# A last LayerNorm that shares six of its tiles with GpSimd, and moves two tiles in one transfer

## The chip, the cores and the metric

The kernel runs on one core of a Trainium2 chip. The metric is device time in microseconds (us) for one launch, as the median of several runs. Beside it stands one execution that the hardware profiler recorded; all rows of the trace come from that one.

## The reference, cut to what matters

One layer of a decoder trunk over 2112 tokens of width 1024 (2048 of a prompt, 64 of a sample group): a mixer (attention and a short convolution), a norm, a mixture of 64 experts, and a last norm. The change is about the last step:

```python
def _layer_norm(x, g, b):
    mu = jnp.mean(x32, axis=-1, keepdims=True)
    var = jnp.mean(jnp.square(x32 - mu), axis=-1, keepdims=True)
    y = (x32 - mu) * lax.rsqrt(var + LN_EPS)
    return (y * g + b)
...
xp = _layer_norm(ALPHA * xp + _moe(xp, ...), ln2_g[l], ln2_b[l])
```

Besides y, the layer returns the new window of keys and values and the last two rows of the gated convolution input (`conv_p`, `conv_s`).

## The kernel before, in words

Four stages follow one another: `stage_mixer`, `stage_dense` (output projection, first norm, router, shared expert), `stage_experts` and `stage_norm`. Each is a block in which every engine runs its own list of instructions, with semaphores between them, and each ends in a barrier of all engines.

The experts have added their outputs into the DRAM tensor `acc_d` (2176 rows of 1024 floats), one row for each token. `stage_norm` takes it in 17 tiles of 128 rows by 1024 columns (512 KB each). Tile i lives in SBUF in a place of its own: the first five (`NORM_FIRST`) in `t_first`, the others in `t_rest`. All work on a tile is in place, so nothing waits for a free buffer.

- SyncE issues the loads. Three (`NORM_FLIGHT`) are issued at the end of `stage_experts` (L1613). In `stage_norm`, load i is issued when load i-3 has landed (L1948). From round 6 (`AHEAD`) on, each round also holds the store of tile i-6 (L1951), which waits for that tile's finish. All of this is one queue in program order.
- ScalarE makes the statistics of a tile (`statistics`): a copy that sums the row (L1963), the negated mean (L1965), a squaring pass that sums again (L1967), and the root (L1969). For the tiles in `ON_DVE`, which are 0 and 8, VectorE makes mean and variance itself (`variance`: two batch-norm instructions at L1986 and one that joins them at L1988), and ScalarE only takes the root (L1974).
- VectorE goes through the tiles in order. For each it waits for the statistics, then centres (L1996, or L1993 for a tile of its own statistics): (t + minus) * g in one pass. Then it takes the reciprocal of the root (L2006), drains, and finishes (L1999): t * rstd + b in one pass. With that the tile may be stored. The statistics of tile i+2, where it is one of VectorE's, stand between the reciprocal and the drain of tile i.
- GpSimd and TensorE do nothing in `stage_norm`.

Both passes of VectorE are `scalar_tensor_tensor` with two tensors from SBUF: the tile, and `lg` or `lb`, the weight and bias rows that were broadcast to all partitions.

At the end of `stage_mixer`, SyncE waits for `s_kept`, stores `conv_p` and `conv_s` (L301, L302), stores the last tile of the mixer's output, and waits for all of it to land. GpSimd has made the two small tiles just before (L355, L357) and then has nothing left.

Of the kernel before, what the change touches and what calls it, by code (L numbers as in the profile page):

```python
# [21 lines left out]
ACT = mybir.ActivationFunctionType  # L22
ALU = mybir.AluOpType
AX_X = mybir.AxisListType.X

P = 128
D = 1024
# [25 lines left out]
OVMAX = 64  # L53
OVP = OVMAX // 2
MORE = NE + 2 * OVMAX
NORM_FIRST, NORM_FLIGHT = 5, 3

# [60 lines left out]
class Phase:  # L120
# [11 lines left out]
    def sem(self, name):  # L132
        return self.ctx.enter_context(self.nc.semaphore(f"{self.name}_{name}"))
# [14 lines left out]
def stage_mixer(nc, io, ss, s_wout):  # L148
    with ExitStack() as ctx:
# [48 lines left out]
        spr2 = lambda kv: q_raw[:, 2 * kv:2 * kv + 2, 0:SK]  # L198
        spT = lambda q: q_raw[:, 4 + q, 0:5 * P].rearrange("p (b r) -> p b r", b=5)

        s_const, s_zero, s_samp, s_tail = sem("const"), sem("zero"), sem("sample_loaded"), sem("tail_out")
        s_passed = sem("passed")
        s_x, s_xh, s_xl, s_tab = sem("x_loaded"), sem("x_hi"), sem("x_lo"), sem("rope_loaded")
        s_qkv, s_copied, s_rope, s_kvst, s_shift = sem("qkv"), sem("qkv_copied"), sem("roped"), sem("kv_stored"), sem("shifted")
# [7 lines left out]
        s_halo, s_bt, s_conv = sem("halo"), sem("b_T"), sem("conv")  # L212
        s_cvsq, s_cvcat, s_cvst = sem("conv_squared"), sem("conv_cat"), sem("conv_stored")
        s_folded, s_ss, s_sse = sem("squares_folded"), sem("sumsq"), sem("sumsq_saved")
        s_regroup, s_sprob, s_st, s_sT, s_spv = sem("sample_q"), sem("sample_probs"), sem("sample_T"), sem("sample_T_copied"), sem("sample_pv")
        s_state, s_kept = sem("state_stored"), sem("state_kept")
        s_front, s_front_hi = sem("dense_front_loaded"), sem("dense_front_hi")

        pieces = [(io["w_qkv"][:, k:k + 2], q_raw[:, k:k + 2, :], qh[:, k:k + 2, :], ql[:, k:k + 2, :]) for k in range(0, KC, 2)]
# [26 lines left out]
        @block.sync  # L246
        def _(sp):
            def load_x(i):
                sp.dma_start(xr[:], io["xT"][bass.ds(i, 1)].rearrange("o p k t -> (o p) k t")).then_inc(s_x, 16)

            def load_rope(i):
                sp.dma_start(rope[:], io["rope"][bass.ds(i, 1)].rearrange("o p c -> (o p) c")).then_inc(s_tab, 16)

            def load_w(first, end):
                for n in range(first, end):
                    src, loaded, hi, lo = pieces[n]
                    sp.dma_start(loaded, src).then_inc(s_raw[n], 16)

            def step(i, k):
                if not (isinstance(i, int) and i == LAST):  # L260
                    hold(sp, s_xl, i + 1, s_passed)
                    load_x(i + 1)
                hold(sp, s_rope, i + 1, s_passed)
                if not (isinstance(i, int) and i == LAST):
                    load_rope(i + 1)
                sp.dma_start(io["kv_all"][bass.ds(i, 1), :, 0].rearrange("o p c -> (o p) c"),
                             qk[:, 8:10, :].rearrange("p h d -> p (h d)")).then_inc(s_kvst, 16)
                sp.dma_start(io["kv_all"][bass.ds(i, 1), :, 1].rearrange("o p c -> (o p) c"),
                             vv[:, 2, :]).then_inc(s_kvst, 16)
                if isinstance(i, int) and i == LAST:  # L270
                    for dst, src in sample_in:
                        sp.dma_start(dst, src).then_inc(s_samp, 16)
                if isinstance(i, int) and i == LAST:
                    for half, (done, sent) in enumerate(((s_u, s_wout[0]), (s_c, s_wout[1]))):
                        hold(sp, done, TILES, s_passed)
                        sp.dma_start(w_out_raw[:, half * 4:half * 4 + 4], io["w_out"][:, half * 4:half * 4 + 4]).then_inc(sent, 16)
                if not (isinstance(i, int) and i == 0):
                    store(i - 1)

            def store(i):  # L280
                hold(sp, s_cvcat, i + 1, s_passed)
                sp.dma_start(io["cat"][bass.ds(i, 1), :, GQ:KC].rearrange("o p k t -> (o p) k t"), cv[:]).then_inc(s_cvst, 16)
                hold(sp, s_cat, i + 1, s_passed)
                sp.dma_start(io["cat"][bass.ds(i, 1), :, 0:GQ].rearrange("o p k t -> (o p) k t"), cat[:]).then_inc(s_catst, 16)

            load_x(0)
            load_w(0, N_QKV)
            load_rope(0)
            load_w(N_QKV, len(pieces))
            steps(step)  # L290
            steady(sp, step)
            step(LAST, 0)
            sp.wait_ge(s_b, TILES)
            sp.wait_ge(s_cvst, 16)
            sp.wait_ge(s_catst, 16)
            sp.dma_start(cat0, io["cat"][0]).then_inc(s_front, 16)
            sp.dma_start(x0, io["x_rows"][0:P]).then_inc(s_front, 16)
            sp.dma_start(ln_g, io["ln1_g"].partition_broadcast(P)).then_inc(s_front, 16)
            sp.dma_start(ln_b, io["ln1_b"].partition_broadcast(P)).then_inc(s_front, 16)
            sp.wait_ge(s_kept, 2)  # L300
            sp.dma_start(io["conv_p"], state_p[:]).then_inc(s_state, 16)  # L301
            sp.dma_start(io["conv_s"], state_s[:]).then_inc(s_state, 16)  # L302
            store(LAST)
            sp.wait_ge(s_front, 64)
            sp.wait_ge(s_state, 32)
            sp.wait_ge(s_cvst, 16 * TILES)
            sp.wait_ge(s_catst, 16 * TILES)
            sp.wait_ge(s_kvst, 32 * TILES)

        @block.gpsimd  # L310
        def _(pool):
# [43 lines left out]
            nc.gpsimd.tensor_copy(state_p[:], gated[:, :, 0:2]).then_inc(s_kept, 1)  # L355
            pool.wait_ge(s_gT, TILES)
            nc.gpsimd.tensor_copy(state_s[:], gs[:, :, :, DEC_S:DEC_S + 2]).then_inc(s_kept, 1)  # L357
            pool.wait_ge(s_tail, 32)

        @block.scalar  # L360
        def _(act):
# [128 lines left out]
            for half in range(2):  # L490
                for g in range(GQ):
                    A(qTs(half).rearrange("p (b g t) -> p g b t", b=4, g=GQ)[:, g],
                      qT[:, g, half * 32:half * 32 + 32].rearrange("p (b t) -> p b t", b=4), ACT.Copy)
            act.drain().then_inc(s_regroup, 1)
            for kv in range(KVH):
                act.wait_ge(s_max, 2 * LAST + kv + 1)
                for half in range(2):
# [198 lines left out]
        def _(pe):  # L696
# [159 lines left out]
                                 start=False, stop=True).then_inc(s_spv, 1)  # L856

            pe.wait_ge(s_samp, SAMPLE_IN)
            pe.wait_ge(s_regroup, 1)
            pe.wait_ge(s_pT1, LAST)  # L860
            sample_scores(0)
            project_b(LAST, 0, lambda: sum_squares(LAST - 1))
# [650 lines left out]
def stage_experts(nc, io, ov, raw, ent, s_ent, s_w, s_norm):  # L1513
    PAIRS = NE // 2
    with ExitStack() as ctx:
# [69 lines left out]
        def _(sp):  # L1585
# [23 lines left out]
            sp.dma_start(ln_g[:], io["ln2_g"].partition_broadcast(P)).then_inc(s_norm[0], 16)  # L1609
            sp.dma_start(ln_b[:], io["ln2_b"].partition_broadcast(P)).then_inc(s_norm[0], 16)  # L1610
            hold(sp, s_add, 32 * e, s_sp_passed)
            for i in range(NORM_FLIGHT):
                sp.dma_start(t_first[:, i], io["acc_d"][i * P:(i + 1) * P]).then_inc(s_norm[1 + i % NORM_FLIGHT], 16)  # L1613

        @block.gpsimd
        def _(pool):
# [299 lines left out]

def stage_norm(nc, io, first, s_norm):
    FLIGHT, AHEAD = NORM_FLIGHT, 6  # L1920
    t_first, lg, lb = first
    with ExitStack() as ctx:
        ph = Phase(nc, ctx, "ln")
        sb, sem = ph.sb, ph.sem
        t_rest = sb("t", [P, TILES - NORM_FIRST, D])
        sb("place_of_first_and_g", [P, 6 * D])
        t = lambda i: t_first[:, i] if i < NORM_FIRST else t_rest[:, i - NORM_FIRST]
        st, mv = sb("st", [P, TILES, 2, 6]), sb("mv", [P, TILES, 2])
        total, minus, square = sb("total", [P, TILES]), sb("minus", [P, TILES]), sb("square", [P, TILES])
        eps = sb("eps", [P, 1])  # L1930
# [3 lines left out]
        sb("place_of_b", [P, 2 * D])  # L1934
        s_const, s_t, s_st = s_norm[0], s_norm[1:], sem("stored")
        s_var, s_std, s_out = sem("eps_or_var"), sem("std"), sem("out")
        ON_DVE = (0, 8)
        block = ctx.enter_context(nc.Block())

        def loaded(eng, i):  # L1940
            eng.wait_ge(s_t[i % FLIGHT], 16 * (i // FLIGHT + 1))

        @block.sync
        def _(sp):
            for i in range(TILES + AHEAD):
                if FLIGHT <= i < TILES:
                    loaded(sp, i - FLIGHT)
                    sp.dma_start(t(i), io["acc_d"][i * P:(i + 1) * P]).then_inc(s_t[i % FLIGHT], 16)  # L1948
                if i >= AHEAD:
                    sp.wait_ge(s_out, i - AHEAD + 1)  # L1950
                    sp.dma_start(io["y"][(i - AHEAD) * P:(i - AHEAD + 1) * P], t(i - AHEAD)).then_inc(s_st, 16)  # L1951
            sp.wait_ge(s_st, 16 * TILES)

        @block.scalar
        def _(act):
# [3 lines left out]
            act.drain()  # L1959

            def statistics(i):
                loaded(act, i)
                A(scratch[:, 0], t(i), ACT.Copy, accum_out=total[:, i:i + 1])  # L1963
                act.drain()  # L1964
                A(minus[:, i:i + 1], total[:, i:i + 1], ACT.Copy, scale=-1.0 / D)  # L1965
                act.drain()  # L1966
                A(scratch[:, 1], t(i), ACT.Square, bias=minus[:, i:i + 1], accum_out=square[:, i:i + 1])  # L1967
                act.drain()  # L1968
                A(std[:, i:i + 1], square[:, i:i + 1], ACT.Sqrt, bias=eps[:, 0:1], scale=1.0 / D).then_inc(s_std, 1)  # L1969

            for i in range(TILES):
                if i in ON_DVE:
# [6 lines left out]
        def _(dve):  # L1979
# [8 lines left out]
                V.bn_aggr(mv[:, i, :], st[:, i]).then_inc(s_var, 1)  # L1988

            def centre(i):  # L1990
                if i in ON_DVE:
                    dve.wait_ge(s_var, ON_DVE.index(i) + 2)
                    V.scalar_tensor_tensor(t(i), t(i), mv[:, i, 0:1], lg[:], ALU.subtract, ALU.mult)  # L1993
                else:
                    dve.wait_ge(s_std, i + 1)
                    V.scalar_tensor_tensor(t(i), t(i), minus[:, i:i + 1], lg[:], ALU.add, ALU.mult)  # L1996

            def finish(i):
                V.scalar_tensor_tensor(t(i), t(i), rstd[:, i:i + 1], lb[:], ALU.mult, ALU.add).then_inc(s_out, 1)  # L1999

            variance(0)
            dve.wait_ge(s_const, 32)
            for i in range(TILES):
                centre(i)
                dve.wait_ge(s_std, i + 1)
                V.reciprocal(rstd[:, i:i + 1], std[:, i:i + 1])  # L2006
                if i + 2 in ON_DVE:
                    variance(i + 2)
                dve.drain()  # L2009
                finish(i)  # L2010


def build(nc, io):
# [79 lines left out]
```

## Time and profile before

| | us |
|---|---|
| median of 3 runs | 2188.52 (2188.01 to 2193.3) |
| profiled execution, its own time | 2189.05 |
| its span in the trace | 2187.3 |
| end of the experts' last scatter to end of the span | about 57 |
| VectorE busy from 2130.00 to the end | 46.92 |
| ScalarE busy in the same stretch | 43.65 |
| GpSimd and TensorE busy in it | 0.00 |

The span runs from the first to the last instruction that the profiler recorded; the execution's own time is 1.75 us longer. Busy times say how long an engine had an instruction in it. What they don't say is which engine the others waited for: that is read from the timeline. The whole change but two small stores lies in the last 57 us.

### The profile page before, as it was taken

Reading aid. Unit: us, or ns where it says so; the run is one execution under the profiler, and the core shown is the slowest. Engines: PE = TensorE matmul, PEld = TensorE weight load, DVE = VectorE, ACT = ScalarE, POOL = GpSimd, SP = SyncE. Lnnn points to the kernel's source line nnn. Section 1 sums busy time; section 2 is a strip of 40 time slices with the busy share of each in tenths; the row PEclk is TensorE's granted clock in tenths of the full one; section 3 lists DMA queues with packets and bytes.
Section 4 is the critical chain, followed back from the end, with each engine's and each line's share of the span. In section 5 each row is a group of like instructions: output and inputs, shape, how many; then the busy total and the mean of one; then the engine's idle time right before and its main releaser. Section 6 shows DMA issues by size and latency. Waiting matters only on the chain. (4 is left out here: it accounts for less than half of the span.)

```text
span 2187.3 us, 36501 instructions
## 1 busy us (share of the span) xinstructions
PE 2059.7 (94%) x11572; PEld 1744.8 (80%) x11572; DVE 1429.8 (65%) x2732; ACT 1205.8 (55%) x2123; POOL 572.4 (26%) x659
## 2 busy tenths in 40 slices
PE   6999999999889999996999999999999999999970
PEld 5777777877678888874898998998998888888860
DVE  5454444444567877776777777777777777777738
ACT  4443443433533333323677777777767777776647
POOL 1111111111112323233333333333333333333320
PEclk9999999999999999997999999999999999999995
DMA  6011011011452323245799999999999999999958
GB/s 230 30 37 44 29 36 44 29 36 34 163 201 78 115 77 115 77 160 197 224 281 303 276 290 301 275 290 300 285 279 286 292 293 295 292 288 284 285 108 316
DMA packets 115435, 414.34 MB, mean 189 GB/s; under 512 B 35409, under 2 KB 40017, under 8 KB 89457
## 3 DMA queue, kind: packets, MB, share of 16 engines
q1 hardware_dynamic: 77488, 290.54, 36.1%
q0 software_dynamic: 37872, 122.90, 24.8%
q8 instruction: 36, 0.59, 0.1%
q14 instruction: 39, 0.31, 0.0%
HBM read 317.17 MB, written 98.38 MB: 190 GB/s over the span
## 5 line engine op out<-in xcount | busy, mean ns | idle before, releaser
L1865 PE MATMUL ex_psU<-ex_xs,ex_guh 128*128 128x384 f32 (+5 forms) x2016 | 621.5, 372 | 2.4 <-DVE ex_xs L1793 2.4
L1867 PE MATMUL ex_psU<-ex_xs,ex_gul 128*128 128x192 f32 (+5 forms) x2016 | 523.4, 260 | 0.0
L1865 PEld LDWEIGHTS ex_psU<-ex_xs,ex_guh 128*128 128x128 f32 x2016 | 379.0, 188 | 34.6 <-DVE ex_xs L1793 2.8
L1867 PEld LDWEIGHTS ex_psU<-ex_xs,ex_gul 128*128 128x128 f32 x2016 | 384.8, 191 | 2.5
L1630 POOL DMA_INDIRECT acc_d<-ex_y,ex_rows x128 | 198.8, 1553 | 401.6 <-ACT ex_y L1708 388.9
L1647 POOL DMA_INDIRECT ex_xg<-h_d,entries x128 | 144.9, 1132 | 347.9 <-issue 217.8
L1843 PE MATMUL ex_psY<-ex_dnh,ex_hdh 128*128 128x512 f32 x508 | 209.7, 413 | 2.1 <-issue 1.1
L1845 PE MATMUL ex_psY<-ex_dnh,ex_hdl 128*128 128x512 f32 x508 | 199.9, 394 | 0.0
L1844 PE MATMUL ex_psY<-ex_dnl,ex_hdh 128*128 128x512 f32 x508 | 198.8, 391 | 0.0
L1708 ACT ACTIVATE ex_y<-ex_psY,ex_use 128x512 f32<-128x512 f32 x254 | 169.0, 679 | 27.7 <-PE ex_psY L1845 27.3
L1770 DVE TENSOR_TENSOR ex_gu<-ex_psU,ex_lo 128x384 f32<-128x384 f32 (+5 forms) x128 | 77.3, 604 | 151.2 <-ACT ex_lo L1670 151.1
L1793 DVE TENSOR_TENSOR ex_xs<-ex_psX,ex_xs 128x512 fp32r<-128x512 f32 (+5 forms) x125 | 130.7, 1046 | 61.7 <-ACT ex_xs L1698 60.0
L715 PE MATMUL mi_psG<-mi_gh,mi_xh 128*128 128x512 f32 x408 | 168.9, 414 | 2.1 <-DVE mi_gl L537 2.1
L1788 DVE TENSOR_TENSOR ex_gul<-mi_g_raw,ex_guh 128x1024 fp32r<-128x1024 f32 x128 | 155.9, 1220 | 13.7 <-ACT ex_guh L1691 13.6
L1788 DVE TENSOR_TENSOR ex_gul<-mi_g_place,ex_guh 128x1024 fp32r<-128x1024 f32 x128 | 155.9, 1220 | 8.5 <-ACT ex_guh L1691 8.5
L715 PE MATMUL mi_psG<-mi_gl,mi_xh 128*128 128x512 f32 x408 | 160.6, 394 | 0.0
L715 PE MATMUL mi_psG<-mi_gh,mi_xl 128*128 128x512 f32 x408 | 160.4, 393 | 0.0
L1670 ACT ACTIVATE ex_lo<-ex_psU 128x384 f32<-128x384 f32 (+5 forms) x128 | 66.9, 523 | 159.4 <-PE ex_psU L1867 159.0
L1691 ACT ACTIVATE ex_guh<-mi_g_raw 128x1024 fp32r<-128x1024 f32 x128 | 134.0, 1049 | 16.3 <-PEq L888 16.3
L1851 PE MATMUL ex_psX<-ex_ident,ex_xg 128*128 128x128 f32 x1008 | 131.4, 273 | 12.2 <-DMA ex_xg<-h_d,entries 12.2
L1691 ACT ACTIVATE ex_guh<-mi_g_place 128x1024 fp32r<-128x1024 f32 x128 | 134.0, 1049 | 0.0
L1851 PEld LDWEIGHTS ex_psX<-ex_ident,ex_xg 128*128 128x128 f32 x1008 | 115.8, 141 | 21.2 <-DMA ex_xg<-h_d,entries 12.3
(398 smaller groups left out, 4186.5 us busy)
## 6 DMA issues: line engine op xcount, KB each, us to landing
mi_g_raw<-w_experts SPq DMA_DIRECT2D x96, 1024.0 KB, 8.4
mi_g_place<-w_experts SPq DMA_DIRECT2D x96, 1024.0 KB, 9.0
mi_xr<-xT SPq DMA_DIRECT2D x17, 512.0 KB, 3.7
acc_d<-de_acc SPq DMA_DIRECT2D x17, 512.0 KB, 3.0
h_d<-de_h POOLq DMA_DIRECT2D x17, 512.0 KB, 6.8
de_cr<-cat SPq DMA_DIRECT2D x16, 512.0 KB, 5.8
de_xr<-x_rows SPq DMA_DIRECT2D x16, 512.0 KB, 5.0
mi_g_raw<-w_conv SPq DMA_DIRECT2D x6, 1024.0 KB, 25.0
```

What stands on the lines that cost most here:

```text
L715: last = nc.tensor.matmul(psG[:, (k + j) % 2, :], a[:, k, kc, :], b[:, j, kc, :], start=(kc == 0 and n == 0), stop=(kc == KC - 1 and n == 2))
L1630: nc.gpsimd.indirect_dma_start(out=io["acc_d"], out_offset=bass.IndirectOffsetOnAxis(ap=rows[0:r, 2 * b + t:2 * b + t + 1].bitcast(U32), a ...
L1647: nc.gpsimd.indirect_dma_start(out=xg[0:r, k, :], out_offset=None, in_=io["h_d"], in_offset=bass.IndirectOffsetOnAxis(ap=ent[0:r, k, 0:1]. ...
L1691: A(hi, src, ACT.Copy).then_inc(s_round, 1)
L1708: A(y[0:r, k, half * 512:(half + 1) * 512], sums(u)[0:r], ACT.Copy, scale=use[0:r, k, 1:2].bitcast(F32)).then_inc(s_y, 1)
L1788: V.tensor_tensor(lo, src, hi.bitcast(F32), ALU.subtract).then_inc(s_split, 1)
L1843: nc.tensor.matmul(out, lh, rh, start=start, stop=False)
L1844: nc.tensor.matmul(out, lh, rl, start=False, stop=False)
L1845: return nc.tensor.matmul(out, ll, rh, start=False, stop=stop)
L1851: last = nc.tensor.transpose(rows_T(p, t)[:, kc * P:(kc + 1) * P], xg[:, 2 * b + t, kc * P:(kc + 1) * P], ident[:])
L1865: nc.tensor.matmul(psU[:, f, half, 0:2 * n].rearrange("p (s n) -> p s n", s=2), guh[:, b, kc, c0:c0 + P], rows_split(e)[:, kc, :, 0:n], st ...
L1867: last = nc.tensor.matmul(psU[:, f, half, 0:n], gul[:, b, kc, c0:c0 + P], rows_split(e)[:, kc, 0, 0:n], start=False, stop=(kc == KC - 1))
```

## The change

- In `stage_norm`, the tiles `ON_POOL` = 1, 3, 6, 8, 11, 13 are finished on GpSimd. VectorE still centres them and takes the reciprocal. Then its drain raises `s_centred`, and GpSimd multiplies the tile by rstd (`tensor_scalar`), drains, and adds b (`tensor_tensor`), both in place.
- `ON_DVE` becomes 0, 5, 10, 14: three tiles after the first have their statistics on VectorE instead of one.
- Loads and stores go by groups (`norm_group`): tile 0 alone, then seven pairs (1 and 2, ... 13 and 14), then 15 and 16 alone. In a pair, partition p holds rows 2p and 2p+1 of the pair's 256 rows, 8 KB that lie side by side in DRAM. Three groups (five tiles) are issued before the stage, and the store of group n-4 stands in round n of SyncE's list.
- The last tile is handled as 64 rows in place of 128.
- In `stage_mixer`, the stores of `conv_p` and `conv_s` move from SyncE's queue to the end of GpSimd's list. Some semaphores are merged or renamed.

```diff
-NORM_FIRST, NORM_FLIGHT = 5, 3
+NORM_FIRST, NORM_FLIGHT, NORM_GROUPS = 5, 3, 10
...
-            sp.wait_ge(s_kept, 2)
-            sp.dma_start(io["conv_p"], state_p[:]).then_inc(s_state, 16)
-            sp.dma_start(io["conv_s"], state_s[:]).then_inc(s_state, 16)
             store(LAST)
             sp.wait_ge(s_front, 64)
-            sp.wait_ge(s_state, 32)
...
-            pool.wait_ge(s_tail, 32)
+            pool.wait_ge(s_kept, 2)
+            pool.dma_start(io["conv_p"], state_p[:]).then_inc(s_tail, 16)
+            pool.dma_start(io["conv_s"], state_s[:]).then_inc(s_tail, 16)
+            pool.wait_ge(s_tail, 64)
...
-            for i in range(NORM_FLIGHT):
-                sp.dma_start(t_first[:, i], io["acc_d"][i * P:(i + 1) * P]).then_inc(s_norm[1 + i % NORM_FLIGHT], 16)
+            for n in range(NORM_FLIGHT):
+                sp.dma_start(t_first[:, norm_group(n)[0]:norm_group(n)[-1] + 1], norm_rows(io["acc_d"], n)).then_inc(s_norm[1 + n], 16)
...
+def norm_group(n):
+    return range(1) if n == 0 else range(2 * n - 1, 2 * n + 1) if n < NORM_GROUPS - 2 else range(n + 7, n + 8)
+
+def norm_rows(dram, n):
+    first, last = norm_group(n)[0], norm_group(n)[-1]
+    rows = dram[first * P:min((last + 1) * P, T)]
+    return rows.rearrange("(p j) d -> p j d", j=len(norm_group(n)))
...
-        ON_DVE = (0, 8)
+        ON_DVE, ON_POOL = (0, 5, 10, 14), (1, 3, 6, 8, 11, 13)
...
-            for i in range(TILES + AHEAD):
-                if FLIGHT <= i < TILES:
-                    loaded(sp, i - FLIGHT)
-                    sp.dma_start(t(i), io["acc_d"][i * P:(i + 1) * P]).then_inc(s_t[i % FLIGHT], 16)
-                if i >= AHEAD:
-                    sp.wait_ge(s_out, i - AHEAD + 1)
-                    sp.dma_start(io["y"][(i - AHEAD) * P:(i - AHEAD + 1) * P], t(i - AHEAD)).then_inc(s_st, 16)
-            sp.wait_ge(s_st, 16 * TILES)
+            for n in range(NORM_GROUPS + AHEAD):
+                if FLIGHT <= n < NORM_GROUPS:
+                    loaded(sp, norm_group(n - FLIGHT)[0])
+                    sp.dma_start(group_at(n), norm_rows(io["acc_d"], n)).then_inc(s_t[n % FLIGHT], 16)
+                if n >= AHEAD:
+                    for i in norm_group(n - AHEAD):
+                        finished(sp, i)
+                    sp.dma_start(norm_rows(io["y"], n - AHEAD), group_at(n - AHEAD)).then_inc(s_st, 16)
+            sp.wait_ge(s_st, 16 * NORM_GROUPS)
+
+        @block.gpsimd
+        def _(pool):
+            for n, i in enumerate(ON_POOL):
+                pool.wait_ge(s_centred, n + 1)
+                nc.gpsimd.tensor_scalar(t(i), t(i), of(rstd, i), None, ALU.mult)
+                pool.drain()
+                nc.gpsimd.tensor_tensor(t(i), t(i), lb[:], ALU.add).then_inc(s_out_pool, 1)
...
                 if i + 2 in ON_DVE:
                     variance(i + 2)
-                dve.drain()
-                finish(i)
+                if i in ON_POOL:
+                    dve.drain().then_inc(s_centred, 1)
+                else:
+                    dve.drain()
+                    finish(i)
```

## Rows read from the trace of the kernel before

**Rows 1.** Stretches: length, busy us (PE, PEld, DVE, ACT, POOL), PE clock, DMA share, GB/s.
```profile
2142.00:2154.00 12.00, 0.00 (x0) 0.00 (x0) 10.64 (x13) 11.18 (x25) 0.00 (x0) 0.50 1.02 409
...
2172.00:2187.30 15.30, 0.00 (x0) 0.00 (x0) 11.94 (x15) 8.23 (x18) 0.00 (x0) 0.50 0.52 209
```

**Rows 2.** Timeline, first part of the norm: start, duration, instruction, idle time before it.
```profile
2138.92 1.28 DVE L1996 SCALAR_TENSOR_TENSOR ex_t_first<-ex_t_first,ln_minus,ex_ln_g 128x1024 f32<-128x1024 f32 x1 [0.50 <-ACT ln_std L1969]
...
2141.57 0.29 ACT L1969 ACTIVATE ln_std<-ln_square,ln_eps 128x1 f32<-128x1 f32 x1
...
2144.55 0.29 ACT L1969 ACTIVATE ln_std<-ln_square,ln_eps 128x1 f32<-128x1 f32 x1
```

**Rows 3.** Timeline, last part of the norm.
```profile
2180.40 1.28 DVE L1999 SCALAR_TENSOR_TENSOR ln_t<-ln_t,ln_rstd,ex_ln_b 128x1024 f32<-128x1024 f32 x1
...
2181.60 1.28 DVE L1996 SCALAR_TENSOR_TENSOR ln_t<-ln_t,ln_minus,ex_ln_g 128x1024 f32<-128x1024 f32 x1
...
2183.03 1.28 DVE L1999 SCALAR_TENSOR_TENSOR ln_t<-ln_t,ln_rstd,ex_ln_b 128x1024 f32<-128x1024 f32 x1
```

**Rows 4.** Timeline, tile 7 with the statistics of tile 8 on VectorE.
```profile
2153.82 1.28 DVE L1996 SCALAR_TENSOR_TENSOR ln_t<-ln_t,ln_minus,ex_ln_g 128x1024 f32<-128x1024 f32 x1 [0.26 <-ACT ln_std L1969]
...
2156.74 1.28 DVE L1999 SCALAR_TENSOR_TENSOR ln_t<-ln_t,ln_rstd,ex_ln_b 128x1024 f32<-128x1024 f32 x1
```

**Rows 5.** VectorE's waits in the norm: total us, times, longest.
```profile
DVE ex_t_first L1996 <- ACT ln_std L1969: 1.3, 4, 0.5
DVE ln_t L1996 <- ACT ln_std L1969: 0.5, 2, 0.3
```

**Rows 6.** Timeline, ScalarE's start on tile 1, and SyncE's load after the third landed.
```profile
2135.80 1.04 ACT L1963 ACTIVATE ln_scratch<-ex_t_first 128x1024 f32<-128x1024 f32 x1
2136.60 2.22 SPq L1948 DMA_DIRECT2D ln_t<-acc_d  x2
```

**Rows 7.** GpSimd's instructions by shape: count, busy us, mean ns, idle before.
```profile
L347 POOL TENSOR_TENSOR mi_pr<-mi_pr,mi_rd 128x1024 f32<-128x1024 f32 x16 | 30.3, 1893 | 167.2 <-DVE mi_rd L576 167.2
L338 POOL TENSOR_TENSOR mi_sq<-mi_sq 128x256 f32<-128x256 f32 x16 | 11.9, 741 | 137.1 <-ACT mi_sq L399 137.1
...
L340 POOL TENSOR_TENSOR mi_sq<-mi_sq 128x128 f32<-128x128 f32 x16 | 7.3, 457 | 2.3
L329 POOL COPY mi_kT<-mi_kT 128x128 f32<-128x128 f32 x16 | 4.7, 294 | 0.3 <-issue 0.3
...
L316 POOL MEMSET mi_gated<- 128x520 f32 x1 | 0.6, 560 | 0.0
...
L316 POOL MEMSET mi_kT<- 128x256 f32 x1 | 0.3, 335 | 0.0
```

**Rows 8.** Two short instructions over the whole span: count, min/median/max ns.
```profile
L1623 POOL COPY ex_rows<-ex_use x64: 189/193/801, 1041.7 to 2111.2; 128x2 int32<-128x2 int32 x64
...
L560 DVE TENSOR_TENSOR mi_sk<-mi_sinks,mi_mx x32: 153/155/268, 49.7 to 553.6; 128x4 f32<-128x4 f32 x32
```

**Rows 9.** Timeline, GpSimd's and VectorE's instructions side by side at three places.
```profile
55.99 0.30 POOL L329 COPY mi_kT<-mi_kT 128x128 f32<-128x128 f32 x1
56.04 0.27 DVE L560 TENSOR_TENSOR mi_sk<-mi_sinks,mi_mx 128x4 f32<-128x4 f32 x1
...
1088.20 1.22 DVE L1788 TENSOR_TENSOR ex_gul<-mi_g_raw,ex_guh 128x1024 fp32r<-128x1024 f32 x1
1088.66 0.80 POOL L1623 COPY ex_rows<-ex_use 128x2 int32<-128x2 int32 x1
...
1102.34 1.23 DVE L1793 TENSOR_TENSOR ex_xs<-ex_psX,ex_xs 128x1024 fp32r<-128x1024 f32 x1 [0.69 <-ACT ex_xs L1698]
...
1103.27 0.19 POOL L1623 COPY ex_rows<-ex_use 128x2 int32<-128x2 int32 x1
```

**Rows 10.** Timeline, end of the mixer: GpSimd's last instruction, VectorE's last.
```profile
592.75 0.86 POOL L357 COPY mi_state_s<-mi_gs 128x64 f32<-128x64 f32 x1 [18.09 <-ACT mi_gs L428]
...
605.98 2.29 DVE L677 TENSOR_TENSOR mi_gl<-mi_g_raw,mi_gh 128x2048 fp32r<-128x2048 f32 x1 [0.43 <-ACT mi_gh L482]
```

More of the change, by code:

```diff
@@ L199, in stage_mixer @@
         spT = lambda q: q_raw[:, 4 + q, 0:5 * P].rearrange("p (b r) -> p b r", b=5)
-        s_const, s_zero, s_samp, s_tail = sem("const"), sem("zero"), sem("sample_loaded"), sem("tail_out")
+        s_const, s_zero, s_samp, s_tail = sem("const"), sem("zeroed_then_sample_q"), sem("sample_loaded"), sem("caches_and_states_out")
         s_passed = sem("passed")
@@ L214, in stage_mixer @@
         s_folded, s_ss, s_sse = sem("squares_folded"), sem("sumsq"), sem("sumsq_saved")
-        s_regroup, s_sprob, s_st, s_sT, s_spv = sem("sample_q"), sem("sample_probs"), sem("sample_T"), sem("sample_T_copied"), sem("sample_pv")
-        s_state, s_kept = sem("state_stored"), sem("state_kept")
+        s_sprob, s_st, s_sT, s_spv = sem("sample_probs"), sem("sample_T"), sem("sample_T_copied"), sem("sample_pv")
+        s_kept = sem("state_kept")
         s_front, s_front_hi = sem("dense_front_loaded"), sem("dense_front_hi")
@@ L493, in _ @@
                       qT[:, g, half * 32:half * 32 + 32].rearrange("p (b t) -> p b t", b=4), ACT.Copy)
-            act.drain().then_inc(s_regroup, 1)
+            act.drain().then_inc(s_zero, 1)
             for kv in range(KVH):
@@ L858, in _ @@
             pe.wait_ge(s_samp, SAMPLE_IN)
-            pe.wait_ge(s_regroup, 1)
+            pe.wait_ge(s_zero, 5)
             pe.wait_ge(s_pT1, LAST)
@@ L1915, in stage_experts @@
     return t_first, ln_g, ln_b
+def norm_group(n):
[4 more added lines that the diff above has]
+    return rows.rearrange("(p j) d -> p j d", j=len(norm_group(n)))
 def stage_norm(nc, io, first, s_norm):
-    FLIGHT, AHEAD = NORM_FLIGHT, 6
+    FLIGHT, AHEAD = NORM_FLIGHT, 4
+    LAST = TILES - 1
     t_first, lg, lb = first
@@ L1926, in stage_norm @@
         sb("place_of_first_and_g", [P, 6 * D])
-        t = lambda i: t_first[:, i] if i < NORM_FIRST else t_rest[:, i - NORM_FIRST]
+        rows_of = lambda i: NSAMP if i == LAST else P
+        t = lambda i: (t_first[:, i] if i < NORM_FIRST else t_rest[:, i - NORM_FIRST])[0:rows_of(i)]
+        group_at = lambda n: (t_first[:, norm_group(n)[0]:norm_group(n)[-1] + 1] if n < FLIGHT else
+                              t_rest[:, norm_group(n)[0] - NORM_FIRST:norm_group(n)[-1] + 1 - NORM_FIRST])[0:rows_of(norm_group(n)[-1])]
+        of = lambda stats, i: stats[0:rows_of(i), i:i + 1]
         st, mv = sb("st", [P, TILES, 2, 6]), sb("mv", [P, TILES, 2])
@@ L1936, in stage_norm, with finished @@
         s_var, s_std, s_out = sem("eps_or_var"), sem("std"), sem("out")
-        ON_DVE = (0, 8)
+        s_centred, s_out_pool = sem("centred_for_pool"), sem("out_pool")
+        ON_DVE, ON_POOL = (0, 5, 10, 14), (1, 3, 6, 8, 11, 13)
         block = ctx.enter_context(nc.Block())
         def loaded(eng, i):
-            eng.wait_ge(s_t[i % FLIGHT], 16 * (i // FLIGHT + 1))
+            n = next(n for n in range(NORM_GROUPS) if i in norm_group(n))
+            eng.wait_ge(s_t[n % FLIGHT], 16 * (n // FLIGHT + 1))
+        def finished(eng, i):
+            if i in ON_POOL:
+                eng.wait_ge(s_out_pool, ON_POOL.index(i) + 1)
+            else:
+                eng.wait_ge(s_out, i + 1 - sum(j < i for j in ON_POOL))
         @block.sync
         def _(sp):
-            for i in range(TILES + AHEAD):
-                if FLIGHT <= i < TILES:
-                    loaded(sp, i - FLIGHT)
-                    sp.dma_start(t(i), io["acc_d"][i * P:(i + 1) * P]).then_inc(s_t[i % FLIGHT], 16)
-                if i >= AHEAD:
-                    sp.wait_ge(s_out, i - AHEAD + 1)
-                    sp.dma_start(io["y"][(i - AHEAD) * P:(i - AHEAD + 1) * P], t(i - AHEAD)).then_inc(s_st, 16)
-            sp.wait_ge(s_st, 16 * TILES)
+            for n in range(NORM_GROUPS + AHEAD):
[14 more added lines that the diff above has]
+                nc.gpsimd.tensor_tensor(t(i), t(i), lb[:], ALU.add).then_inc(s_out_pool, 1)
         @block.scalar
@@ L1961, in statistics @@
             def statistics(i):
+                r = rows_of(i)
                 loaded(act, i)
-                A(scratch[:, 0], t(i), ACT.Copy, accum_out=total[:, i:i + 1])
+                A(scratch[0:r, 0], t(i), ACT.Copy, accum_out=of(total, i))
                 act.drain()
-                A(minus[:, i:i + 1], total[:, i:i + 1], ACT.Copy, scale=-1.0 / D)
+                A(of(minus, i), of(total, i), ACT.Copy, scale=-1.0 / D)
                 act.drain()
-                A(scratch[:, 1], t(i), ACT.Square, bias=minus[:, i:i + 1], accum_out=square[:, i:i + 1])
+                A(scratch[0:r, 1], t(i), ACT.Square, bias=of(minus, i), accum_out=of(square, i))
                 act.drain()
-                A(std[:, i:i + 1], square[:, i:i + 1], ACT.Sqrt, bias=eps[:, 0:1], scale=1.0 / D).then_inc(s_std, 1)
+                A(of(std, i), of(square, i), ACT.Sqrt, bias=eps[0:r, 0:1], scale=1.0 / D).then_inc(s_std, 1)
             for i in range(TILES):
@@ L1990, in centre @@
             def centre(i):
+                r = rows_of(i)
                 if i in ON_DVE:
@@ L1995, in centre @@
                     dve.wait_ge(s_std, i + 1)
-                    V.scalar_tensor_tensor(t(i), t(i), minus[:, i:i + 1], lg[:], ALU.add, ALU.mult)
+                    V.scalar_tensor_tensor(t(i), t(i), of(minus, i), lg[0:r], ALU.add, ALU.mult)
             def finish(i):
-                V.scalar_tensor_tensor(t(i), t(i), rstd[:, i:i + 1], lb[:], ALU.mult, ALU.add).then_inc(s_out, 1)
+                V.scalar_tensor_tensor(t(i), t(i), of(rstd, i), lb[0:rows_of(i)], ALU.mult, ALU.add).then_inc(s_out, 1)
             variance(0)
@@ L2005, in _ @@
                 dve.wait_ge(s_std, i + 1)
-                V.reciprocal(rstd[:, i:i + 1], std[:, i:i + 1])
+                V.reciprocal(of(rstd, i), of(std, i))
                 if i + 2 in ON_DVE:
                     variance(i + 2)
-                dve.drain()
-                finish(i)
+                if i in ON_POOL:
+                    dve.drain().then_inc(s_centred, 1)
+                else:
+                    dve.drain()
+                    finish(i)
 def build(nc, io):
```

## The prediction

> **What bounds the kernel now.** I read the busy times by stretch first, then the timeline of the norm, then VectorE's waits, and last what GpSimd's instructions cost elsewhere in the kernel. Only the last 57 us are touched, so the question is which engine paces the norm.
>
> By the stretches, both ScalarE and VectorE are near full in the first part (11.18 and 10.64 of 12 us), and VectorE in the last: 11.94 us of 15.30, with nothing left to do after 2184.31 [rows 1]. The timeline tells the order. In the first part ScalarE sets the pace: one root comes 2.98 us after the other, and VectorE waits for them, 1.8 us in six waits [rows 2, 5]. After tile 7 VectorE sets it: finish to finish takes 2.63 us, which is two passes of 1.20 us each and 0.23 us for the reciprocal and the drain between them [rows 3]. DMA is full only early, at 409 GB/s; the norm moves some 17.7 MB in all, 43 us at that rate, so from 2130 it could be through by 2173. It has slack while VectorE works to 2184.31, and its share of the last stretch is 0.52 [rows 1]. So a gain has to come out of VectorE, and ScalarE must not take it back.
>
> From the centring of tile 1, which starts at 2138.92, to the end of the last finish at 2184.31 are 45.39 us [rows 2, 3]. What follows is one store and its landing: 2187.3 less 2184.31 is 3.0 us. The forecast rebuilds this stretch.
>
> **What the change takes from VectorE.** A tile that GpSimd finishes costs VectorE the centring, the reciprocal and the drain: 1.20 + 0.23 = 1.43 us in place of 2.63 [rows 3]. Statistics on VectorE stretch the way from centring to finish from 1.43 us to 2.92 (2153.82 to 2156.74), so they cost 1.49 us each [rows 3, 4]. After tile 0 there are three of them: 5, 10 and 14. Sixteen tiles then take 10 x 2.63 + 6 x 1.43 + 3 x 1.49 = 26.3 + 8.6 + 4.5 = 39.4 us.
>
> ScalarE, from the root of tile 1 on, has 12 tiles at 2.98 us and three roots at 0.29 us, 36.6 us [rows 2]. It is no longer the slower one, but it lies close: where VectorE runs through a short tile it meets ScalarE and waits. Before, such waits were 1.8 us; I take between 0 and that.
>
> **The start.** Tile 1 now comes in one transfer with tile 2. ScalarE began on tile 1 at 2135.80, before the third load had landed at 2136.60 [rows 6]. The same 1.5 MB must now have landed first, so all that follows starts 0.8 us later. That packets are of 8 KB instead of 4 I cost at nothing: early on DMA is already at 409 GB/s, later it has slack [rows 1].
>
> **What GpSimd's two passes cost.** The trace has no such pass in the norm, so bounds come from other stages [rows 7]. The add (two tensors, in place): 457 ns for 128 columns and 741 for 256 give 2.22 ns a column and 0.17 us fixed, hence 2.44 us for 1024. Below stands the 1.89 us of L347, of the same size but with a broadcast operand. I take 2.44, since L340 is the same kind of instruction. The scaling reads one tensor: from below, the copy of 128 columns at 0.29 us and the slope of the memsets, (560 - 335) / 264 = 0.85 ns, give 1.06 us; from above again 1.89. I take 1.06, as the copy also reads one tensor. GpSimd then needs 3.5 us for a tile. The shortest distance between its tiles is two tiles of VectorE, at least 1.43 + 2.63 = 4.06 us, so it keeps up by itself.
>
> **Whether the two engines run side by side** is the term that decides. Both passes of VectorE have two inputs in SBUF, and GpSimd reads SBUF in both of its own. The trace has a few moments of this kind, all short. GpSimd's copy at L1623 takes 193 ns in the median and 801 at most [rows 8]. That longest one starts in the middle of a two-input pass of VectorE (1088.20, 1.22 us) and ends 0.04 us after it. Beside a pass that takes one of its inputs from PSUM the same copy takes its 0.19 us [rows 9]. The other way round, L560, two inputs from SBUF, takes 155 ns and once 268: beside a GpSimd copy that ends at 56.29, it ends at 56.31 [rows 8, 9]. So each has waited for the other to the end.
>
> The rows show this for instructions of 0.2 to 1.2 us only. The Trainium skill says it in general (SBUF — State Buffer, Who interferes with whom): GpSimd's port is VectorE's second one, an instruction of VectorE with two SBUF inputs and one of GpSimd that reads SBUF exclude each other, and the later one stands still for the whole of the earlier. By that rule the sum below holds in full; if long passes could share, its largest term would be gone. No row here shows a long pass of GpSimd beside one of VectorE with two SBUF inputs.
>
> I take the exclusion as whole. Of GpSimd's time the fixed 0.18 us of each instruction is spent outside it, so a tile holds VectorE up for 0.88 + 2.26 = 3.14 us, six tiles for 18.8 us. Off that comes what VectorE does meanwhile without a second input: one reciprocal and drain for each such tile, about 0.2 us, and once the statistics of tile 14 beside the add of tile 11, 1.3 us. Those of 5 and 10 stand ahead of the drain that releases tiles 3 and 8, and cover nothing. 18.8 - 2.5 = 16.3 us. A finish moved to GpSimd thus saves VectorE 1.20 us and costs it some 2.7.
>
> **What costs nothing.** In the mixer the two small stores are now GpSimd's, ready at 593.6; the block ends with VectorE's pass at 605.98 + 2.29 = 608.3 [rows 10]. That leaves 14 us for two small stores. If that cover were gone, it would be the issue of two DMAs. SyncE loses a wait there which was over by then. In the norm a load stands behind the store of a group, and that store behind GpSimd's tile: the last load (tile 16) behind the store of tiles 7 and 8, around 2173. ScalarE reaches tile 16 some microseconds later, and VectorE near 2192. The last tile has half the rows but the same columns, so its passes are as long, and its store is 0 to 0.6 us shorter; I take nothing.
>
> **The sum.** 2138.92 + 0.8 + 39.4 + 16.3 = 2195.4, and 3.0 behind it: a span of 2198.4, 11.1 us more than 2187.3. ScalarE adds no wait, since VectorE is the later one throughout. The profiled execution took 2189.05 in all, 0.5 above the median of the runs; I add the 11.1 to the median: 2199.6 us. With the add at 1.89 us it is 3.3 less (2196.3); with the scaling at 1.89 it is 5.0 more (2204.6).
>
> **Rivals.**
> - *No exclusion.* Against it stand the few short rows; for it, that no long pair is in the trace. Then 2138.92 + 0.8 + 39.4 + 1.8 of waits for ScalarE + 3.0 = 2183.9, 3.4 less than before: 2185.1 us. This is the other side. The balance lies at 45.4 - 0.8 - 39.4 = 5.2 us of VectorE held up, 0.9 us for each of GpSimd's tiles; below that the change does not lose.
> - *Half of it.* Only part of GpSimd's passes holds VectorE up, say the scaling or half of each pass, as when ports are given away word by word. With 8 us held up: 0.8 + 39.4 + 8 = 48.2 against 45.4, 2191.3 us.
> - *Everything goes well.* No exclusion, no wait for ScalarE, tile 1 not late, the last store 0.6 us shorter: 45.4 - 39.4 + 0.6 = 6.6 us less, 2181.9.
> - *DMA becomes the bound.* Excluded by its 2173 above, unless pairs run at a far lower rate than single tiles; no row speaks for that.
>
> **How the numbers follow.** About 0.3%, 6.6 us, is what a measurement of this kernel can tell from no change. Exclusion: 0.6, from 2196 to 2205, all slower by more than that. No exclusion: 0.19, and half: 0.11, both within 0.3%. All goes well: 0.1, at the edge of faster. The predicted time is that of the likeliest, its own range 2196 to 2205. The range takes in the case without exclusion from 2183.5 on, and leaves out the best case and the scaling at its dearest with a further loss.
>
> **What would show it.** In the changed trace, VectorE's passes in the norm that lie beside GpSimd's must last far longer than 1.28 us or stand idle before they start, and GpSimd's scaling and add must be longer than 1.06 and 2.44 us where they came second. If instead VectorE's passes all keep 1.28 us and follow each other as before, the exclusion is wrong. ScalarE should begin tile 1 near 2136.6. If the two engines do exclude each other and the time still comes out below 2190, GpSimd's passes are much shorter than the bounds here, and the step from the mixer's instructions to these is the wrong one.

## The result, and the profile after

The changed kernel takes 2197.94 us in the median of 6 runs (2197.1 to 2200.99), against 2188.87 for the kernel before. The ratio is 1.0042, with a 95% interval of 1.003 to 1.0053: slower by 0.4%, some 9 us. The forecast was 2199.6.

The spans of the two profiled executions, 2199.2 and 2187.3 us, differ by more, 11.9 us. Part of that lies ahead of the norm. SyncE issues the first load of the norm at 2133.41 now and did so at 2130.02 before, 3.4 us later. This is the spread from execution to execution: of the experiments below, which have the same code ahead of the norm but for two copies in some, one issues it at 2127.96 and one at 2135.08. So I measure the norm from the issue of its first load to the end of the span: 57.3 us before, 65.8 us now. The 8.5 us between them are the change. This reading comes from one execution of each kernel; the medians come from all of them.

Here are three stretches of the norm in the changed kernel. Columns as in [rows 1].

```profile
core 0: us, PE busy (x) PEld busy (x) DVE busy (x) ACT busy (x) POOL busy (x), PEclk, DMA share, GB/s
2142.00:2154.00 12.00, 0.00 (x0) 0.00 (x0) 9.48 (x11) 9.72 (x21) 7.23 (x3) 0.50 0.96 354
2166.00:2178.00 12.00, 0.00 (x0) 0.00 (x0) 11.53 (x14) 8.63 (x19) 9.23 (x5) 0.50 0.58 210
2178.00:2190.00 12.00, 0.00 (x0) 0.00 (x0) 11.64 (x13) 5.85 (x13) 10.42 (x4) 0.50 0.58 218
```

VectorE is as full as in [rows 1] although a third of its finishes has gone, ScalarE is far from full, and DMA's share is 0.58. Busy time hides the reason. It shows when the groups of like instructions are read by their mean. These are all passes of VectorE over a tile, and both of GpSimd's (count, busy us, mean ns of one, idle us before).

```profile
L2032 DVE SCALAR_TENSOR_TENSOR ln_t<-ln_t,ln_rstd,ex_ln_b 128x1024 f32<-128x1024 f32 x7 | 16.3, 2322 | 0.5
L1981 POOL TENSOR_SCALAR ln_t<-ln_t,ln_rstd 128x1024 f32<-128x1024 f32 x4 | 15.5, 3876 | 6.2 <-DVEq L2043 6.2
L2029 DVE SCALAR_TENSOR_TENSOR ln_t<-ln_t,ln_minus,ex_ln_g 128x1024 f32<-128x1024 f32 x8 | 12.6, 1581 | 0.4
L1983 POOL TENSOR_TENSOR ln_t<-ln_t,ex_ln_b 128x1024 f32<-128x1024 f32 x4 | 10.1, 2536 | 0.6
...
L2029 DVE SCALAR_TENSOR_TENSOR ex_t_first<-ex_t_first,ln_minus,ex_ln_g 128x1024 f32<-128x1024 f32 x4 | 6.9, 1719 | 2.6 <-ACT ln_std L2001 2.4
L1981 POOL TENSOR_SCALAR ex_t_first<-ex_t_first,ln_rstd 128x1024 f32<-128x1024 f32 x2 | 6.7, 3374 | 19.1 <-DVEq L2043 19.1
L1983 POOL TENSOR_TENSOR ex_t_first<-ex_t_first,ex_ln_b 128x1024 f32<-128x1024 f32 x2 | 6.0, 2996 | 0.3 <-issue 0.3
...
L2032 DVE SCALAR_TENSOR_TENSOR ex_t_first<-ex_t_first,ln_rstd,ex_ln_b 128x1024 f32<-128x1024 f32 x3 | 4.4, 1465 | 0.2
L2026 DVE SCALAR_TENSOR_TENSOR ln_t<-ln_t,ln_mv,ex_ln_g 128x1024 f32<-128x1024 f32 x3 | 3.8, 1276 | 0.1
```

Finishes that took 1.28 us [rows 3] have a mean of 2.32 us. Add up all 28 passes: 7 x 2.322 + 8 x 1.581 + 4 x 1.719 + 3 x 1.465 + 3 x 1.276 for the rows shown, and 3.83 us for the three passes whose rows are left out, make 47.8 us. At 1.28 us each they would be 35.8. So VectorE's passes are 12.0 us longer in sum, for the same work on the same tiles.

The timeline says beside what they are longer. Here VectorE works on tiles 4 and 5 and starts tile 6, while GpSimd finishes tile 3.

```profile
2153.01 1.28 DVE L2029 SCALAR_TENSOR_TENSOR ex_t_first<-ex_t_first,ln_minus,ex_ln_g 128x1024 f32<-128x1024 f32 x1
2153.02 3.90 POOL L1981 TENSOR_SCALAR ex_t_first<-ex_t_first,ln_rstd 128x1024 f32<-128x1024 f32 x1 [2.77 <-DVEq L2043]
...
2154.44 1.82 DVE L2032 SCALAR_TENSOR_TENSOR ex_t_first<-ex_t_first,ln_rstd,ex_ln_b 128x1024 f32<-128x1024 f32 x1
...
2157.07 2.59 POOL L1983 TENSOR_TENSOR ex_t_first<-ex_t_first,ex_ln_b 128x1024 f32<-128x1024 f32 x1 [0.15 <-issue]
...
2157.61 3.14 DVE L2032 SCALAR_TENSOR_TENSOR ln_t<-ln_t,ln_rstd,ex_ln_b 128x1024 f32<-128x1024 f32 x1
...
2160.67 1.27 DVE L2029 SCALAR_TENSOR_TENSOR ln_t<-ln_t,ln_minus,ex_ln_g 128x1024 f32<-128x1024 f32 x1
```

The centring at 2153.01 starts with the scaling and keeps its 1.28 us; it is GpSimd that stands (3.90 us for a scaling that takes 2.84 alone, as the first experiment will show). The finish at 2154.44 is 0.55 us too long. The one at 2157.61 starts inside an add that ends at 2159.66, and ends 1.09 us after it: so most of its own 1.28 us comes behind the add. Going through the trace so, 9.7 of the 12.0 us lie beside six adds and 2.3 us beside scalings.

### The profile page after: what moved, and what is told of

Same layout as the page of the kernel before. It is cut to its first block and busy times, and to the rows that moved or that the text cites. A ratio compares the mean times of both kernels' runs of the same rounds, so it can differ in the third digit from the quotient of the medians.

```text
span 2199.2 us, 36500 instructions
## 1 busy us (share of the span) xinstructions
PE 2060.3 (94%) x11572; PEld 1744.4 (79%) x11572; DVE 1436.4 (65%) x2732; ACT 1201.4 (55%) x2113; POOL 613.0 (28%) x673
```

## The experiments

Two theories stood against each other. *Exclusion*: a VectorE pass with two inputs in SBUF and a GpSimd instruction that reads SBUF shut each other out. *Hand-over*: the loss comes from something else that the change brought, such as the paired transfers, the stores that now wait for GpSimd, or GpSimd being busy at all. Each profiled execution is read as above: the norm from its first load, and the excess of VectorE's passes over 1.28 us each.

| kernel | median us | ratio to before, 95% interval | norm, us | excess, us |
|---|---|---|---|---|
| before | 2188.87 | | 57.3 | 0.1 |
| changed | 2197.94 | 1.0042, 1.003 to 1.0053 | 65.8 | 12.0 |
| weight and bias rows in PSUM | 2186.55 | 0.9981, 0.9972 to 0.999 | 54.6 | 0 |
| no tile on GpSimd | 2191.03 | 1.0007, 0.9998 to 1.0016 | 59.6 | 0.1 |
| GpSimd only adds | 2197.49 | 1.0031, 1.002 to 1.0042 | 64.8 | 11.4 |
| GpSimd only scales | 2187.68 | 0.9993, 0.9983 to 1.0002 | 56.1 | 2.2 |
| GpSimd only writes | 2187.17 | 0.9983, 0.9974 to 0.9992 | 53.8 | 0.1 |
| three tiles on GpSimd | 2198.97 | 1.0042, 1.0026 to 1.0057 | 63.5 | 6.8 |
| PSUM, other lists (first) | 2184.34 | 0.9976, 0.9967 to 0.9985 | 53.0 | 0 |
| PSUM, other lists (second) | 2185.7 | 0.9977, 0.9967 to 0.9987 | 53.7 | 0 |

The kernel before ran again beside each batch, with medians of 2189.83 and 2190.22 us, so ratios are compared, not medians.

### The second input from PSUM

```diff
             output(e - 1, 1, range(4), BLK, last_sums)
+            act.wait_ge(s_norm[0], 32)
+            A(psX[:], ln_g[:], ACT.Copy)
+            A(in_psum(psU), ln_b[:], ACT.Copy)
...
-                    V.scalar_tensor_tensor(t(i), t(i), of(minus, i), lg[0:r], ALU.add, ALU.mult)
+                    V.scalar_tensor_tensor(t(i), t(i), of(minus, i), lg_ps[0:r], ALU.add, ALU.mult)
...
-                V.scalar_tensor_tensor(t(i), t(i), of(rstd, i), lb[0:rows_of(i)], ALU.mult, ALU.add).then_inc(s_out, 1)
+                V.scalar_tensor_tensor(t(i), t(i), of(rstd, i), lb_ps[0:rows_of(i)], ALU.mult, ALU.add).then_inc(s_out, 1)
```

> The changed kernel, but the weight and bias rows that VectorE reads in the norm are first copied to PSUM (ScalarE does it while it waits at the end of the experts), so that VectorE's passes have one input in SBUF; GpSimd still reads its bias from SBUF. Exclusion theory (a VectorE pass with two SBUF inputs and a GpSimd pass that reads SBUF shut each other out): all passes of VectorE fall back to 1.2 to 1.3 us, the 12.0 us by which they are longer in the changed kernel are gone, GpSimd's passes show what they take alone, and the time is 2184 to 2188 us. Rival (the loss comes from the hand-over to GpSimd, the order of the stores or the paired transfers): passes or gaps stay as in the changed kernel, about 2198 us.

Measured: 2186.55 us, inside the expected range. In ratio it is 0.0061 below the changed kernel, 13 us; the norm in the trace is 11.2 us shorter. These are the groups of passes in its trace.

```profile
L2036 DVE SCALAR_TENSOR_TENSOR ln_t<-ln_t,ln_minus,ex_psX 128x1024 f32<-128x1024 f32 (+1 forms) x9 | 11.5, 1276 | 0.4
L2039 DVE SCALAR_TENSOR_TENSOR ln_t<-ln_t,ln_rstd,ex_psU 128x1024 f32<-128x1024 f32 (+1 forms) x8 | 10.2, 1280 | 0.6
...
L1988 POOL TENSOR_SCALAR ln_t<-ln_t,ln_rstd 128x1024 f32<-128x1024 f32 x4 | 11.4, 2842 | 3.2 <-DVEq L2050 3.2
L1990 POOL TENSOR_TENSOR ln_t<-ln_t,ex_ln_b 128x1024 f32<-128x1024 f32 x4 | 9.4, 2358 | 0.6
```

All of VectorE's passes are back at 1.28 us, beside a GpSimd that does just as much, hands over in the same way and holds up the same stores. It also shows what GpSimd's passes take undisturbed: 2.84 us for the scaling and 2.36 us for the add. The hand-over theory falls here. The two copies lie in ScalarE's idle time at the end of the experts (2119.78 to 2121.75, the first load goes out at 2128.79).

### No tile on GpSimd

```diff
-        ON_DVE, ON_POOL = (0, 5, 10, 14), (1, 3, 6, 8, 11, 13)
+        ON_DVE, ON_POOL = (0, 5, 10, 14), ()
```

> The changed kernel with no tile on GpSimd; statistics of tiles 0, 5, 10 and 14 on VectorE, pairs in one transfer and the moved stores stay. Exclusion theory: VectorE needs 16 x 2.63 + 3 x 1.49 = 46.6 us from the centring of tile 1 on, against 45.4 in the kernel before with its waits, so about 2190 us, with all passes at 1.28 us. Rival (paired transfers or the moved stores cost the time): stays near 2198 us.

Measured: 2191.03 us, as expected; a ratio of 1.0007, whose interval holds 1. Pairs in one transfer, the shorter last tile, the moved stores and two more statistics on VectorE together cost little or nothing: the norm is 2.3 us longer than before in the trace. The six tiles on GpSimd cost 65.8 - 59.6 = 6.2 us on top: six finishes of 1.2 us saved, 12.0 us of longer passes, and 1.3 us more of waits for ScalarE (2.4 against 1.1). With the rows in PSUM the same six tiles gain 59.6 - 54.6 = 5.0 us.

### GpSimd only adds, or only scales

The first leaves out the multiplication by rstd for six tiles, the second the addition of b.

```diff
-                nc.gpsimd.tensor_scalar(t(i), t(i), of(rstd, i), None, ALU.mult)
-                pool.drain()
                 nc.gpsimd.tensor_tensor(t(i), t(i), lb[:], ALU.add).then_inc(s_out_pool, 1)
```

> The changed kernel, but GpSimd leaves out the scaling by rstd of its six tiles and only adds the bias. By the changed kernel's trace 9.7 of the 12.0 us of longer VectorE passes lie beside adds and 2.3 beside scalings. Exclusion by instruction: 2.3 us less than the changed kernel, about 2195.5 us. Rival (what counts is GpSimd's total time, however it is spent): scaling is about half of GpSimd's busy time, so 5 to 7 us less, about 2192 us.

```diff
-                nc.gpsimd.tensor_scalar(t(i), t(i), of(rstd, i), None, ALU.mult)
-                pool.drain()
-                nc.gpsimd.tensor_tensor(t(i), t(i), lb[:], ALU.add).then_inc(s_out_pool, 1)
+                nc.gpsimd.tensor_scalar(t(i), t(i), of(rstd, i), None, ALU.mult).then_inc(s_out_pool, 1)
```

> The changed kernel, but GpSimd leaves out the addition of the bias in its six tiles and only scales. Exclusion by instruction: VectorE's passes are longer by some 2.3 us in sum, not 12.0, so about 2188 us. Rival (GpSimd's total time counts): 5 to 7 us less than the changed kernel, about 2192 us.

Measured: with the scaling alone the excess is 2.2 us and the time 2187.7, both as expected, although the scaling is the longer of the two. With the add alone the expectation was missed: 2197.49 us, not 2195.5, and an excess of 11.4 us, more than the 9.7 that adds had in the changed kernel. Still less does it fit the rival by GpSimd's total time, 2192. In the changed kernel the scaling comes first and shifts the add to a moment when VectorE is partly at a reciprocal or at statistics, which need no second input. Alone, the add starts together with VectorE's next centring, as here.

```profile
2150.73 2.35 POOL L1981 TENSOR_TENSOR ex_t_first<-ex_t_first,ex_ln_b 128x1024 f32<-128x1024 f32 x1 [5.38 <-DVEq L2041]
2150.74 3.42 DVE L2027 SCALAR_TENSOR_TENSOR ex_t_first<-ex_t_first,ln_minus,ex_ln_g 128x1024 f32<-128x1024 f32 x1
```

The add keeps its 2.35 us and the centring is 2.14 us longer, in five of the six cases (0.64 us in the first, where VectorE came late from a wait for ScalarE). So the add excludes VectorE nearly from its start to its end. Nor is it a matter of both engines reading the same row: here the centring reads the weights and the add the biases. The scaling does not shut VectorE out in this way, as the same moment with the scaling alone shows.

```profile
2153.01 3.93 POOL L1981 TENSOR_SCALAR ex_t_first<-ex_t_first,ln_rstd 128x1024 f32<-128x1024 f32 x1 [4.58 <-DVEq L2041]
2153.03 1.28 DVE L2027 SCALAR_TENSOR_TENSOR ex_t_first<-ex_t_first,ln_minus,ex_ln_g 128x1024 f32<-128x1024 f32 x1 [0.16 <-ACT ln_std L1999]
...
2154.47 1.83 DVE L2030 SCALAR_TENSOR_TENSOR ex_t_first<-ex_t_first,ln_rstd,ex_ln_b 128x1024 f32<-128x1024 f32 x1
```

Here VectorE gets in first. The scaling takes 3.93 us instead of 2.84, so it stands for 1.1 us behind the centring, which ends at 2154.31. The finish is 0.55 us too long: its own 1.28 us can have begun at 2155.02. So the scaling shuts VectorE out for about 0.7 us, and goes on for another 1.9 us, to 2156.94, most of it beside a finish that moves.

Later in a scaling VectorE is not held up at all. In the same trace the centring of tile 2 starts 1.5 us into the scaling of tile 1 and lies wholly beside it.

```profile
2145.57 2.86 POOL L1981 TENSOR_SCALAR ex_t_first<-ex_t_first,ln_rstd 128x1024 f32<-128x1024 f32 x1 [15.95 <-DVEq L2041]
2147.07 1.28 DVE L2027 SCALAR_TENSOR_TENSOR ex_t_first<-ex_t_first,ln_minus,ex_ln_g 128x1024 f32<-128x1024 f32 x1 [1.62 <-ACT ln_std L1999]
```

Neither is longer than alone, 2.84 and 1.28 us. So what excludes is an early part of the scaling.

### GpSimd only writes

GpSimd leaves out both passes and fills an unused buffer twice. Its six tiles stay centred only.

```diff
-                nc.gpsimd.tensor_scalar(t(i), t(i), of(rstd, i), None, ALU.mult)
+                pool.drain()
+                nc.gpsimd.memset(filled[:, 0:2 * D], 1.0)
                 pool.drain()
-                nc.gpsimd.tensor_tensor(t(i), t(i), lb[:], ALU.add).then_inc(s_out_pool, 1)
+                nc.gpsimd.memset(filled[:, 0:2 * D], 1.0).then_inc(s_out_pool, 1)
```

> The changed kernel, but GpSimd leaves out both passes over its six tiles and instead fills an unused buffer of 128 x 2048 twice, which writes SBUF and reads nothing. VectorE's passes keep their two SBUF inputs. If the exclusion is over the second read path: VectorE's passes stay at 1.28 us, about 2186 us. Rival (GpSimd's writes count as well, or any GpSimd work beside VectorE): fills of some 1.8 us stretch VectorE's passes by about as much, 2195 us or more.

Measured: 2187.17 us where about 2186 was expected, and 2195 or more by the rival. The fills take 1.81 us each, and VectorE's passes, both inputs still in SBUF, stay at 1.28.

```profile
L1984 POOL MEMSET ln_up_to_b<- 128x2048 f32 x6 | 10.8, 1806 | 0.7
...
2158.32 1.28 DVE L2030 SCALAR_TENSOR_TENSOR ln_t<-ln_t,ln_minus,ex_ln_g 128x1024 f32<-128x1024 f32 x1
2158.38 1.81 POOL L1982 MEMSET ln_up_to_b<- 128x2048 f32 x1 [3.02 <-DVEq L2044]
...
2159.75 1.28 DVE L2033 SCALAR_TENSOR_TENSOR ln_t<-ln_t,ln_rstd,ex_ln_b 128x1024 f32<-128x1024 f32 x1
2160.30 1.80 POOL L1984 MEMSET ln_up_to_b<- 128x2048 f32 x1
```

So it is neither GpSimd's work as such nor its writes. With the PSUM kernel this closes the argument from both sides: either engine may work on, as long as VectorE has no second input in SBUF, or GpSimd reads none. That is what the Trainium skill says (SBUF — State Buffer, Who interferes with whom): an instruction of VectorE with two SBUF inputs contends with one of GpSimd that reads SBUF, not with one that only writes it. The same page of the Trainium skill (SBUF: two separate sides) states that whichever of the two starts first has the shared port for the whole instruction while the other stands. That agrees with the add, 2.14 of 2.35 us, and not with the scaling, about 0.7 of 2.84.

### Three tiles on GpSimd

```diff
-        ON_DVE, ON_POOL = (0, 5, 10, 14), (1, 3, 6, 8, 11, 13)
+        ON_DVE, ON_POOL = (0, 5, 10, 14), (3, 8, 13)
```

> The changed kernel with three tiles on GpSimd (3, 8, 13) instead of six. Exclusion: a tile saves VectorE 1.2 us and costs 2.0 to 2.4 us of longer passes (12.0 us over six, where one add was half hidden), so 1 us above the kernel with none for each: about 2194 us. Rival (a fixed cost of bringing GpSimd in at all): about the 2198 us of six tiles, or, if only many tiles hurt, the 2191 us of none.

Measured: 2198.97 us, not the expected 2194. By the median alone the rival of a fixed cost, about 2198 us, would be the better one. But there are only four runs, between 2193.3 and 2200.25 us, and the profiled one is the fastest. What goes ahead of the norm spreads by 7 us from trace to trace, and the traced norms with three tiles and with six are only 2.3 us apart. In the trace the excess is 6.8 us, 2.3 for each tile, as expected. The norm takes 63.5 us, 3.9 above the kernel with none: 1.3 us for a tile, against 1.0 with six. So the loss of VectorE's passes goes by the tile, while the forecast of this kernel's time was missed, and these runs don't rule out a fixed part in it.

### Two other lists, with the rows in PSUM

```diff
-        ON_DVE, ON_POOL = (0, 5, 10, 14), (1, 3, 6, 8, 11, 13)
+        ON_DVE, ON_POOL = (0, 2, 4, 9), (0, 1, 3, 5, 7, 11)
```

> The kernel with weight and bias rows in PSUM, with lists chosen for the durations measured in it (scaling 2.84 us, add 2.36 us on GpSimd): statistics of 0, 2, 4, 9 on VectorE, tiles 0, 1, 3, 5, 7, 11 finished on GpSimd. VectorE starts earlier on tile 1's successors and the last pair no longer waits for GpSimd. Worked through tile by tile: the norm takes 51.5 to 53 us from its first load, against 54.6 with the first lists, so about 2184 us. Rival: a wait for tile 2's load or for the stores in SyncE's order eats it, and it stays at 2186.5 us.

> As the one before it, with statistics of 0, 2, 6, 9 and tiles 1, 3, 5, 7, 9, 11. Tile by tile 53.3 us for the norm, about 2185.5 us. Rival as before: 2186.5 us.

Measured: 0.9976 and 0.9977 of the kernel before, with norms of 53.0 and 53.7 us, near what was expected. Both beat the kernel before, by 0.2%, and the changed one. Against the first PSUM kernel (0.9981) the intervals overlap; only the traces, one execution each, put them 1.6 and 0.9 us ahead, so a gain from the lists isn't shown. The lists were made for GpSimd's durations as measured, 2.84 and 2.36 us, so that its last tile is done well before the end.

## Why the prediction was right

The direction and the place were as forecast, and so was the mechanism in the main: passes of VectorE with two inputs in SBUF stand while GpSimd reads SBUF. That this holds for the whole of every GpSimd instruction was wrong. That 2199.6 comes within 2 us of 2197.94 is in part luck, as the third term shows. The terms of the sum, from the changed trace:

- **The start: forecast 0.8 us, measured 0.** ScalarE begins tile 1 at 2139.22, 5.81 us after the first load's issue; before it was 5.78. Both times it comes right behind ScalarE's root of tile 0. The first pair had landed by then, as the load that waits for it goes out at 2139.22 too; before, the third single load was seen landed only 6.6 us after the first issue [rows 6]. That the same 1.5 MB would take the same time was wrong; why they came sooner was not looked into.
- **VectorE's own work: forecast 39.4 us.** In the PSUM kernel, without any excess, the way from the centring of tile 1 to the end of the last finish is 41.4 us, of which 2.0 are waits for ScalarE. The 39.4 hold.
- **Exclusion: forecast 16.3 us, measured 12.0.** This is the term that was mis-sized. The add was sized well (2.36 us alone against 2.44) and is exclusive almost throughout: 2.14 us of it hold VectorE up, so some 0.2 us do not, close to the 0.18 that the prediction took to lie outside the exclusion, for which it had no row. The scaling was taken as 1.06 us with 0.88 of them exclusive. It takes 2.84 us, beyond the upper bound of 1.89, and excludes VectorE for about 0.7 us, by chance near the 0.88. Two errors stood against each other: had its true length been known and the whole of it been held exclusive, the forecast would have been about 11 us higher (6 x 1.8).
- **GpSimd keeps up: forecast 3.5 us for a tile, measured 5.2** (2.84 + 2.36), more than the 4.06 between two of its tiles. It fell behind once: the scaling of tile 8 starts at 2168.77, when the add of tile 6 ends. So the covers fell otherwise than forecast. The statistics of tile 10, said to cover nothing, lay beside the add of tile 6 and left only 0.34 us of excess there; those of tile 14 lay beside a scaling and not beside the add of tile 11.
- **Waits for ScalarE: forecast 0, measured 1.9 us.** They are ahead of tiles 2 and 3, before GpSimd's passes have pushed VectorE back; the statistics of those tiles are only then ready. The prediction had named this wait (a short tile runs VectorE into ScalarE) and then left it out of the sum. Of the 1.8 us that it read before, 0.5 lie ahead of the centring of tile 1, where its sum starts.
- **The end: forecast 3.0 us, measured 3.4.** The last store, 64 rows, is not shorter. It comes with 2.9 us to its landing, where the last one before, of 128 rows, had 2.6.

The sum is 12.0 + 1.9 + 39.4 + 3.4 = 56.7 us from the centring of tile 1 (the trace has 56.8), where the forecast had 59.5 with its 0.8 and the kernel before 48.4. The change of 8.5 us in the trace and about 9 in the medians lies below the forecast's 11.1 because of the exclusion's size.

Of the rivals, *no exclusion* is refuted by the passes themselves. Its estimate, 2185.1 us, was near what the PSUM kernel took, 2186.55. *Half of it* missed in time, 2191.3 us with 8 us held up where 12.0 were, but it was right in kind: only part of GpSimd's passes holds VectorE up, 12.0 us of six times 5.2. The truth lies between it and the whole exclusion of the sum. The two small stores on GpSimd were hidden, as argued: GpSimd has issued them by 593.5 in the changed trace and waits until 607.9 for the next stage.

## What to carry to other kernels

Before moving elementwise work from VectorE to GpSimd, count the inputs that each side reads from SBUF. Here VectorE's passes ran undisturbed beside GpSimd once their second input, a constant row, lay in PSUM. A pass given away saves what it took and costs what the two exclude each other for; here 1.2 us were saved and 2.0 lost for each tile. Busy time does not show it; the mean duration of the same instruction beside an idle and a busy GpSimd does.

## What the runs showed that was not expected

GpSimd's scaling by a per-partition scalar (128 x 1024, float32) takes 2.84 us alone, longer than its add of two tensors of that size, 2.36 us, though it reads half as much; its fill of 128 x 2048 takes 1.81 us. Why it excludes VectorE for only about a quarter of its time, and early on, is open.
